# Staging tile 1 of the second pass's input after the first pass's last down projection instead of during it

**Profiler page.** How to read it: one execution, slowest core, us unless ns; L and a number is a source line. 1 busy time by engine, 2 the same in 40 slices (tenths; PEclk the granted TensorE clock), 3 DMA queues, 4 the chain that set the end, 5 groups by cost and what they waited for, 6 DMA issues and landing times.

```text
span 2635.2 us, 38494 instructions; the slowest of 8 cores (2625.7 to 2635.2 us)
## 1 busy us (share of the span) xinstructions
PE 2558.5 (97%) x12407; PEld 1221.1 (46%) x12646; DVE 1660.2 (63%) x2789; ACT 590.6 (22%) x1117; POOL 159.3 (6%) x282
## 2 busy tenths in 40 slices
PE   6999999999999999999999999999999999999997
PEld 2565545644444444444444444444444444444443
DVE  4654333487786686696574663359777668667657
ACT  4400334321101101101174013442111110110114
POOL 2000000000000000000000000000000000000002
PEclk9999999999999999999999999999999999999999
DMA  9889986846355445455389436215545445444534
GB/s 239 130 148 162 204 192 151 192 95 109 68 102 91 75 86 96 78 91 106 72 194 234 79 68 153 84 65 97 95 73 100 85 77 96 86 87 76 104 57 157
DMA packets 62911, 300.01 MB, mean 114 GB/s; under 512 B 7040, under 2 KB 9216, under 8 KB 40704
## 3 DMA queue, kind: packets, MB, share of 16 engines
q0 software_dynamic: 40976, 243.84, 50.3%
q1 hardware_dynamic: 21744, 53.70, 6.3%
HBM read 486.29 MB, written 26.74 MB: 195 GB/s over the span
## 4 chain that ended last, share of the span: by engine, by line
PE 92%; DVE 3%; DMA 3%; issue 2%; ACT 0%; POOL 0%; DVEq 0%; ACTq 0%; POOLq 0%; SPq 0%
PE ps L896 53%; PE ps L700 17%; PE ps L830 4%; PE ps L853 4%; PE ps L721 4%; PE ps L944 3%; PE ps L916 2%; PE ps L651 1%; DMA wsl<-w_v 1%; PE ps L679 1%; PE ps L667 1%; DMA wsl<-w_u 1%; DMA xst<-x 0%; DVE xT L1230 0%; PE ps L627 0%
## 5 line engine op out<-in xcount | busy, mean ns | idle before, releaser
L896 PE MATMUL ps<-hT,wsl 128*128 128x512 bf16 x1318 | 315.0, 379 | 2.0 <-DVE ym L1589 0.6
L896 PE MATMUL ps<-hT,wx 128*128 128x512 bf16 x1318 | 301.9, 379 | 1.4
L896 PE MATMUL ps<-hx,wsl 128*128 128x512 bf16 x1312 | 301.4, 379 | 1.7
L1164 ACT ACTIVATE ym<-ps 128x512 f32<-128x512 f32 x132 | 78.8, 597 | 875.5 <-PE ps L896 863.8
L700 PE MATMUL ps<-hT,wsl 128*128 128x512 bf16 x996 | 222.3, 381 | 1.6
L700 PE MATMUL ps<-ym,wsl 128*128 128x512 bf16 x1000 | 220.6, 379 | 1.3
L896 PEld LDWEIGHTS ps<-hT,wsl 128*128 128x128 bf16 x1344 | 131.4, 98 | 159.5 <-issue 1.4
L896 PEld LDWEIGHTS ps<-hT,wx 128*128 128x128 bf16 x1344 | 131.5, 98 | 158.6
L896 PEld LDWEIGHTS ps<-hx,wsl 128*128 128x128 bf16 x1344 | 131.5, 98 | 158.6
L979 ACT ACTIVATE hx<-xT 128x512 f32<-128x512 f32 x218 | 135.7, 624 | 152.9 <-DVE xT L1453 73.3
L896 PE MATMUL ps<-hx,wx 128*128 128x512 bf16 x660 | 157.6, 379 | 0.6
(11 more groups left out here) (181 smaller groups left out, 3149.6 us busy)
## 6 DMA issues: line engine op xcount, KB each, us to landing
wsl<-w_gate POOLq DMA_DIRECT2D x44, 1024.0 KB, 8.0
wsl<-w_up POOLq DMA_DIRECT2D x44, 1024.0 KB, 8.1
wsl<-w_down POOLq DMA_DIRECT2D x40, 768.0 KB, 6.4
xst<-x SPq DMA_DIRECT2D x96, 256.0 KB, 5.8
wsl<-w_out POOLq DMA_DIRECT2D x16, 1024.0 KB, 10.7
y<-xT SPq DMA_DIRECT2D x32, 512.0 KB, 8.8
wsl<-w_down POOLq DMA_DIRECT2D x16, 640.0 KB, 5.8
xT<-x POOLq DMA_DIRECT2D x16, 512.0 KB, 33.8
```

The costliest lines, as they stand in the source:

```text
L896: mm = pe.matmul(ps[:, banks.bank[("made", p) + what + (r,)], :], lhsT=w[:, k, :], rhs=moving(what, m, k), start=(opens and k == 0), stop= ...
L1164: act.activation(out=chain[n % 2], in_=psum("made", p, *what, 0), func=AF.Copy).then_inc(*act_out.tick("second", p, *what))
```

**Timings so far.**

- time before, median of 3 runs: 2636.84 us (2634.55 to 2816.2)
- the profiled execution's own time: 2636.82 us
- its span on the slowest core, core 6: 2635.2 us
- spans of the 8 cores: 2625.7 to 2635.2 us
- TensorE busy: 2558.5 us, 97%
- VectorE, ScalarE busy: 1660.2 us (63%), 590.6 us (22%)
- HBM over the span: 195 GB/s

**Task.**

```python
h = rmsnorm(x, g_mix)
a, u, v = split(h @ w_in)                     # 1024 columns each
x = x + concat(pool(a), u * spatial_mix(rmsnorm(v))) @ w_out
h = rmsnorm(x, g_xattn)                       # cross attention into 256 memory tokens
x = x + softmax(h w_q (m w_k)^T) (m w_v) w_o
h = rmsnorm(x, g_ffn)
x = x + (silu(h @ w_gate) * (h @ w_up)) @ w_down     # hidden width 5632
y = rmsnorm(x, g_final)
```

**Patch.** In the last down projection ScalarE now prepares only tile 0 of the next x, one chunk at every second output (`next_x(0, nn // 2)` at odd nn), and VectorE sums its squares after every second output. The 16 chunks of tile 1 follow the last output: eight, then `rstd_of("fin", 0, 1)`, then the other eight, and all of that stands ahead of the second pass's `v_out` on ScalarE. On VectorE the 16 sums for tile 1 follow the rest of y of tile 0 and stand ahead of y of tile 1. On SyncE's queue the stores are mixed in: loads up to 51, four stores of tile 0, loads 52 to 59, four stores of tile 0, loads 60 to 63, eight stores of tile 1. `SUM_AT` names the outputs after which the stat of tile 0 comes, and gives the same places as the expression that it replaces.

```diff
+SUM_AT = [(5, 1, 1), (4, 1, 1)]
...
-            for n in range(32, 64):
+            for n in range(32, 52):
                 stage(n)
-            for t in range(2):
-                for i in range(8):
-                    store_y(0, t, i)
+            for i in range(4):
+                store_y(0, 0, i)
+            for n in range(52, 60):
+                stage(n)
+            for i in range(4, 8):
+                store_y(0, 0, i)
+            for n in range(60, 64):
+                stage(n)
+            for i in range(8):
+                store_y(0, 1, i)
...
-                    if p == 1 and t == 0:
-                        rstd_of("fin", 0, 1)
...
+                def next_x(t, c):
+                    n = STAGE_NO["scl", 1, t, c]
+                    act.wait_ge(*xst_land[n % 4].at(n))
+                    square(xst[n % 4], T, "mix", 1, t, c)
+                    to_h("mix", G_MIX, 1, t, c, xst[n % 4])
...
-                            if p == 0:
-                                n = 32 + nn
-                                _, _, tt, c = STAGED[n]
-                                act.wait_ge(*xst_land[n % 4].at(n))
-                                square(xst[n % 4], T, "mix", 1, tt, c)
-                                to_h("mix", G_MIX, 1, tt, c, xst[n % 4])
-                if p == 1:
+                            if p == 0 and nn % 2 == 1:
+                                next_x(0, nn // 2)
+                if p == 0:
+                    for c in range(8):
+                        next_x(1, c)
+                    rstd_of("fin", 0, 1)
+                    for c in range(8, KC):
+                        next_x(1, c)
+                else:
                     rstd_twice("fin", 1, 1)
...
-                            if p == 0:
-                                add_square(T, "mix", 1, *ALL_CHUNKS[nn - 1])
+                            if p == 0 and nn % 2 == 0:
+                                add_square(T, "mix", 1, 0, nn // 2 - 1)
...
-                    add_square(T, "mix", 1, *ALL_CHUNKS[-1])
+                    add_square(T, "mix", 1, 0, KC - 1)
                 for c in ahead:
                     if p == 0 or c < KC - Y_POOL[0]:
                         to_y(p, 0, c)
+                if p == 0:
+                    for c in range(KC):
+                        add_square(T, "mix", 1, 1, c)
```

More of the change, by code:

```diff
@@ L946, in pe_prog @@
                             m.then_inc(*summed.tick("dn", p, gi, t, oc))
-                            if gi == LAST and (i, t, cc) == (8 - AHEAD[p], 1, 1):
+                            if gi == LAST and (i, t, cc) == SUM_AT[p]:
                                 stat("fin", p, 0)
@@ L1192, in act_prog @@
                                                scale=gv[:, G_FINAL + oc:G_FINAL + oc + 1]).then_inc(*y_gain.tick(t, oc))
-                            if (i, t, cc) == (8 - AHEAD[p], 1, 1):
+                            if (i, t, cc) == SUM_AT[p]:
                                 (rstd_twice if p else rstd_of)("fin", p, 0)
-                            if p == 0:
-                                n = 32 + nn
-                                _, _, tt, c = STAGED[n]
-                                act.wait_ge(*xst_land[n % 4].at(n))
-                                square(xst[n % 4], T, "mix", 1, tt, c)
-                                to_h("mix", G_MIX, 1, tt, c, xst[n % 4])
-                if p == 1:
+                            if p == 0 and nn % 2 == 1:
[7 more added lines that the diff above has]
+                else:
                     rstd_twice("fin", 1, 1)
```

**Outcome.** The edit cost 0.83% of the run time.

| | before | after |
|---|---|---|
| time, median of the runs | 2636.85 us | 2658.05 us |
| ratio of the times | | 1.0083, 95% interval 1.006 to 1.0106 |
| span of the profiled execution | 2635.2 us (core 6) | 2655.9 us (core 1) |
| spans of the 8 cores | 2625.7 to 2635.2 us | 2645.6 to 2655.9 us |
| TensorE busy | 2558.5 us | 2570.7 us |

What follows compares the result with a forecast made beforehand. TensorE, 92% of the span, was taken as the bound. Removing 8.0 us at the join, adding a 19.8 us stall and 2.8 us of slow clock gave +14.6 us, 2651.4 us, range 2640 to 2668.

Steps and rivals of the forecast that it cites:

- The range and the sign: Whole kernel: slower by 14.6 us, to 2651.4, within 2640 to 2668; being within 2% had chance 0.97.
- The part removed: TensorE at the join: 7.2 us off the last down projection, 0.9 us off before tile 1's stat, together 8.0 us.
- The place of the stall: TensorE waits 19.8 us at the ninth bank, 24 matmuls into part (1,0), until ScalarE's first eviction of values.
- P: The forecast's mark for the new end of the last down projection, put at 1379.6 us; P+20.0 is 20.0 us later.
- The floor: Rival at the ninth bank: loads hide fully, ScalarE's work alone stalls TensorE 10.8 us; 2642 us, chance 0.15.
- Load 51: Tile 1's x for chunk 3 on SyncE's queue: issued at P+7.1, there by P+12.
- load 52: Tile 1's x for chunk 4, behind four stores on SyncE's queue: issued at P+11.1, landed at P+18.2.
- Rival 2: SyncE's queue: stores weigh fully, 13.5 us for loads 52 and 60, a stall of 32.6 us; 2664 us, chance 0.17.
- load 60: Tile 1's x for chunk 12, behind four more stores on SyncE's queue: forecast to land at P+34.0.
- The queue rule: SyncE's queue: descriptors are consumed in order, so load 52 can't pass four stores; taken to support the 19.8 us stall.
- The clock: TensorE after the stall at the ninth bank: a low clock costs 2.8 us more.
- Nothing else is late: After the join: stores land by P+63, VectorE's evictions after the values want them no earlier than P+76.

Runs made afterwards that it cites:

- e4: Changed kernel with tile 1's preparation left out except its first and last chunk, loads included; ratio to before 0.9981 (0.9935 to 1.0027).
- e5: Changed kernel with the eight evictions of tile 0's values put among tile 1's chunks on ScalarE; ratio to before 1.0038.
- e1: Changed kernel without tile 1's 16 loads of x, ScalarE's and VectorE's work kept; ratio to before 1.0004 (0.9957 to 1.0052).
- e3: Changed kernel with three of the second pass's four w_v panels loaded only to a sixteenth; ratio to before 1.0073.
- e2: Changed kernel without the eight stores of tile 0's y, evictions waiting for VectorE's y instead; ratio to before 1.0021.
- e8: Changed kernel with all tile 1 loads ahead of tile 0's eight stores in SyncE's queue; 2648.5 us, ratio to before 1.0040.
- e9: Changed kernel with 24 chunks in the projection, four evictions moved earlier, two stores ahead and six behind load 63; 2642.1 us, ratio to before 1.0023.

**Why the prediction was right, and where a step missed.**

- **The range and the sign**: 2658 us lies in 2640 to 2668, and the loss is 21.2 us against 14.6 forecast, within 2%. It lies 1 us above the forecast's own narrower range of 2646 to 2657, and the stall of 26.2 us on core 6 above its 15 to 25.
- **The part removed**: 8.0 us forecast, 8.4 measured on core 6 (7.4 + 1.0); both stats without a wait. e4's join, 8.2 us shorter, says the same without the cost beside it. On the other seven cores the same two terms are 4.7 to 6.8 us: the sum was worked out on the one core that had most to gain.
- **The place of the stall**: the ninth bank, 24 matmuls into part (1,0), released by the eviction: as forecast. The forecast P+20.0 came out as 1386.47 + 56 x 0.216 - 1378.41 = P+20.2. e5 moved the evictions, and the wait went.
- **The floor** of 10.8 us: 10.9 in e1.
- **The step that missed** is "Load 51 ... is issued at P+7.1 and is there by 12", and with it the sum for load 52, "four stores drain in 6.6 us from P+7.9, and the load takes its own 3.7: P+18.2". Load 51 was there at P+18.0 and load 52 at P+24.1 (and load 50, taken as there by P+7, at P+11.5), since panels of w_v on the other queue took the engines; in e3, without them, load 51 lands in 2.7 us instead of 10.6. Chunks 5 to 15 were then about 5.4 us late in step (P+44.0 against P+38.6), and the stall 24.9 us on core 1 and 26.2 on core 6, not 19.8. The rows had the hint: the w_v row of 12.5 us stood beside the loads, and I costed it for its own landing but not for what it does to x. Rival 2 named it and priced load 52 rightly (P+24.6), but not load 60, which took 6.3 us and not 13.5.
- **The queue rule.** The row first: load 52 landed 14.4 us after its issue, with the stores. By the Trainium skill, "DMA: Bandwidth & Descriptors", section "Queues, rings and completion order", a ring's descriptors are consumed in order; e2 and e8 agree, load 52 comes 5 us sooner with no store ahead. The same section says that an engine goes round-robin between the rows by packets. The trace comes near it in the numbers of packets, 74 against 56 in those 5 us; their own time differs, 1.05 us (0.968 x 80 / 74) against 0.10 us (0.068 x 80 / 56, and the same 0.10 from 1400 to 1409 with q0 empty, 0.708 x 144 / 976). That would leave x 6.8% of the engines. It is a reading of the rows: a run with smaller packets for w_v was not made.
- **The clock**: 2.8 us forecast, 1.5 measured on core 6, so there this term was 1.3 us too large and took a little off the other miss. Over the eight cores the 40 matmuls behind the wait take 10.09 to 11.43 us, 1.5 to 2.8 more than at full clock. The waits of 3.6 to 4.4 us before cost 1.5 to 2.7 on the four cores that had them. Six times the idle time cost no more; the forecast had taken the dearest case.
- **Nothing else is late**: true of the changed kernel, whose pooling part waits no more than before. The stall had a part in that: the last store left at 1436.69 on core 1, and the first panel of w_a, held back with TensorE, at 1445.33. In e9, with the stall gone and six more stores behind load 63, w_a came 5 us ahead of the last store, and the stores were late. e4 has no stall either, but its stores leave early, and its pooling part takes no longer than before. What cost time was thus late stores without a stall to cover them.

**What to carry over.**

Moving work past a point needs a check of what it is queued in front of; here 18 us of ScalarE's work stood in front of an eviction with 12 us of slack left (P+7.0 to P+18.8), and no transfer speed could mend that. When transfers on two queues meet, cost each for what it does to the other and not only for its own landing. Work the sum out on more than one core: the gain here was 8.4 us on one and 4.7 on another. And when a wait is taken out and the time doesn't follow, look for the transfers that it had kept apart.

**What the runs showed of the hardware that was not expected.**

- A 256 KB load of x took 2.7 us with nothing beside it (e3), 9.7 us beside 1024 KB panels on GpSimd's queue and no store (e2), and 14.4 us with both (the changed kernel). From 1390 to 1395 x and y had 6.8% of the engines' time for 56 of 130 packets.
- TensorE idle for 22.7 to 26.2 us cost 1.5 to 2.8 us of slow clock afterwards, no more than the 1.5 to 2.7 us after 3.6 to 4.4 us of idle before.
- Eight stores left for the last moment (e8) held nothing up, with no other queue's transfers beside them (median landing 7.4 us from 1409 to 1418); in e9 the last stores, next to the panels of w_a, landed up to 42.2 us after their issue and held VectorE for 18.2 us.
